# Gathers of cached values spread over a hybrid decoder's attention stage, and the output projection started without a stage barrier

## The edit

Each of the 112 pieces of sample work is put at step k * 160 // 112 in place of step k. The first four value and four key tiles are gathered at the end of the state-space stage, into buffers at an address fixed there, and later gathers run four tiles ahead. In the state-space stage two of TensorE's first input products come ahead of the products within a block. The barrier between attention and the output projection is gone: the last block's turn, the samples' last sums and their norm are called from within the projection's first rows. The projection has six row buffers, filled once the last key tile is reduced, and its small loads are issued during attention. TensorE's first products of a sample also wait for the turns already due (a shared PSUM bank).

```diff
+def pool_gather_v(g, T):
+    if T >= 4:
+        g.pool.wait_ge(g.v_done, T - 3)
+    g.pool.indirect_dma_start(out=g.vb[T % 4][:].rearrange("p a b -> p (a b)"), out_offset=None, in_=g.cache_v,
+                              in_offset=bass.IndirectOffsetOnAxis(ap=g.idx[:, T // 16, T % 16:T % 16 + 1], axis=0)).then_inc(g.v_in[T % 4], 16)
...
+        g.buf_at = up32(g.nc.sbuf_base)
+        g.kt = [at("s_kt%d" % j, [128, 4, 512], F32, g.buf_at + 8192 * j) for j in range(4)]
+        g.vb = [at("s_vb%d" % j, [128, 4, 512], BF16, g.buf_at + 32768 + 4096 * j) for j in range(4)]
...
         def pe_all():
-            pe_matrices()
+            pe_weights()
+            pe.wait_ge(s_wB, 8)
             pe_samples_in()
             pe.wait_ge(s_u8, 512)
-            pe.wait_ge(s_wB, 8)
-            pe_in(0)
+            pe_in(0), pe_in(1)
+            pe_within()
             for n in range(16):
-                if n < 15:
+                if 1 <= n < 15:
                     pe_in(n + 1)
                 if n == 1:
...
+            pool.wait_ge(s_py, 16)
+            pool.wait_ge(s_el, 8)
+            pool.wait_ge(s_h, 16)
+            for T in range(4):
+                pool_gather_v(g, T), pool_gather_k(g, 16 + T, g.kt)
+
         sp_load(), sp_out()
...
-        kt_ = [F("s_kt%d" % j, [128, 4, 512]) for j in range(4)]
-        vb_ = [F("s_vb%d" % j, [128, 4, 512], BF16) for j in range(4)]
+        kt_, vb_ = g.kt, g.vb
...
+        assert g.nc.sbuf_base <= g.buf_at, (g.nc.sbuf_base, g.buf_at)
+        g.sb("s_bufs", [128, (g.buf_at + 49152 - up32(g.nc.sbuf_base)) // 4], F32, st_)
+        osb = [F("osb%d" % j, [128, 8, 129]) for j in range(2)]
...
-        slot_of = dict(enumerate(ORDER))
+        slot_of = {k * len(STEPS) // len(ORDER): x for k, x in enumerate(ORDER)}
...
         def pool_params():
-            for T in range(3):
-                pool_gather_v(T), pool_gather_k(g, 16 + T, kt_)
             pool.memset(pdz[:], 0.0).then_inc(s_pm, 1)
...
-                if T + 3 < 64:
-                    pool_gather_k(g, T + 3, kt_)
+                if T + 4 < 64:
+                    pool_gather_k(g, T + 4, kt_)
             else:
                 if jj == 0 and s_:
                     pool.memset(pdz[:, :, :, s_ - 1], 0.0)._wait_ge(s_v, 16 * s_).then_inc(s_pm, 1)
-                if T + 3 < 64:
-                    pool_gather_v(T + 3)
+                if T + 4 < 64:
+                    pool_gather_v(g, T + 4)
...
+
+                turned = sum(l + 5 < m for l in last_m)
+                if turned:
+                    pe.wait_ge(s_mx, turned)
...
-                m = pe.matmul(pmx[0:NSC, h * 128:(h + 1) * 128], lhsT=idf[0:16, NSC * h:NSC * h + NSC], rhs=vall[:, h * 128:(h + 1) * 128],
+                m = pe.matmul(pso[0:NSC, h * 128:(h + 1) * 128], lhsT=idf[0:16, NSC * h:NSC * h + NSC], rhs=vall[:, h * 128:(h + 1) * 128],
...
                     pe_turn(last_m.index(m - 5), ob, 128)
-            pe_turn(15, ob, 128)
-            pe.wait_ge(s_mx, 16)
-            pe_pick()
-            pe_turn(16, sob, NSC)
+
+        def pe_end(k):
+
+            if k == 0:
+                pe_pick()
+            elif k == 1:
+                pe_turn(15, ob, 128)
+            elif k == 3:
+                pe_turn(16, sob, NSC)
...
-            act_store(15)
-            act_squares(16, osm, NSC)
-            act.activation(out=mixT[:, 0:4, SEQ:NCOL], in_=ptp[:, 0:16].rearrange("p (h s) -> p h s", s=NSC), func=AF.Copy)._wait_ge(s_tp, 17).then_inc(s_mx, 1)
...
+        def act_end(k):
+            if k == 0:
+                act_store(15)
+                act_squares(16, osm, NSC)
+            elif k == 2:
+                act.activation(out=mixT[:, 0:4, SEQ:NCOL], in_=ptp[:, 0:16].rearrange("p (h s) -> p h s", s=NSC), func=AF.Copy)._wait_ge(s_tp, 17).then_inc(s_mx, 1)
...
+            dve_mean(15, 128)
+
+        def dve_end(k):
+            if k == 1:
+                dve_mean(16, NSC)
+            elif k == 2:
+                dve_scale(16, osm, sob, NSC)
+            if k:
+                return
+            dve_scale(15, of, ob, 128)
...
-        g.stage_end()
+        g.pe_end, g.dve_end, g.act_end, g.mix_done, g.sums_out = pe_end, dve_end, act_end, s_mx, s_osb
+        g.att_top = g.nc.sbuf_base
...
-        xt = [at("oxt%d" % j, [128, D], F32, mT_at + 90272 - 16384 + 4096 * j) for j in range(3)]
-        xb = [at("oxb%d" % j, [128, D], BF16, mT_at + 90272 - 4096 + 2048 * j) for j in range(2)]
+
+        NX = 6
+        assert mT_at + 4096 <= g.buf_at and g.buf_at + 4096 * NX <= mT_at + 90272
+        xt = [at("oxt%d" % j, [128, D], F32, g.buf_at + 4096 * j) for j in range(NX)]
+        xb = [at("oxb%d" % j, [128, D], BF16, mT_at + 2048 * j) for j in range(2)]
...
+        def wait_out(e, i):
+
+            h, n = s_st[i % NX]
+            e.wait_ge(h, n + 16 * (i // NX + 1))
...
-            def load(i):
-                c0, n = TILES[i]
-                if i >= 3:
-                    sp.wait_ge(s_xb, i - 2)
-                    sp.wait_ge(s_st[i % 3], 16 * (i // 3))
-                sp.dma_start(out=xt[i % 3][:n, :], in_=g.xp[c0:c0 + n, :] if i < 16 else g.xs).then_inc(s_xt[i % 3], 16)
-            load(0), load(1)
             sp.dma_start(out=cvw[:], in_=g.convw).then_inc(s_par, 16)
             sp.dma_start(out=cvb[:], in_=g.convb).then_inc(s_par, 16)
             sp.dma_start(out=bufT[:], in_=g.sconv).then_inc(s_par, 16)
+
+            def load(i):
+                c0, n = TILES[i]
+                if i >= NX:
+                    sp.wait_ge(s_xb, i - NX + 1)
+                    wait_out(sp, i - NX)
+                sp.dma_start(out=xt[i % NX][:n, :], in_=g.xp[c0:c0 + n, :] if i < 16 else g.xs).then_inc(s_xt[i % NX][0], 16)
+            sp.wait_ge(g.k_red, 64)
+            for i in range(NX):
+                load(i)
             for i, (c0, n) in enumerate(TILES):
-                if i < 15:
-                    load(i + 2)
                 sp.wait_ge(s_x, i + 1)
-                sp.dma_start(out=g.xscr[c0:c0 + n, :], in_=xt[i % 3][:n, :]).then_inc(s_st[i % 3], 16)
+                sp.dma_start(out=g.xscr[c0:c0 + n, :], in_=xt[i % NX][:n, :]).then_inc(s_st[i % NX][0], 16)
+                if NX <= i + 4 < 17:
+                    load(i + 4)
...
+                    if i in (0, 12, 16):
+                        pe.wait_ge(g.mix_done, 15 + (i + 3) // 9)
+                    if i == 1:
+                        pe.wait_ge(g.sums_out, 48)
                     if i >= 2:
                         pe.wait_ge(s_x, i - 1)
                     for hf in range(2):
                         for kc in range(8):
                             m = pe.matmul(px[i % 2][:n, hf, :], lhsT=mixT[:, kc, c0:c0 + n], rhs=wob[:, kc, hf * 512:(hf + 1) * 512], start=(kc == 0), stop=(kc == 7))
                     m.then_inc(s_px, 1)
+                g.pe_end(i)
                 if i >= 2:
                     c0, n = TILES[i - 2]
...
-                    dve.wait_ge(s_xt[i % 3], 16 * (i // 3 + 1))
-                    dve.tensor_tensor(out=xt[i % 3][:n, :], in0=xt[i % 3][:n, :], in1=px[i % 2][:n, :, :].rearrange("p a b -> p (a b)"), op=ALU.add)._wait_ge(s_px, i + 1).then_inc(s_x, 1)
+                    wait_in(dve, i)
+                    dve.tensor_tensor(out=xt[i % NX][:n, :], in0=xt[i % NX][:n, :], in1=px[i % 2][:n, :, :].rearrange("p a b -> p (a b)"), op=ALU.add)._wait_ge(s_px, i + 1).then_inc(s_x, 1)
+                if i == 0:
+                    g.dve_end(0)
...
+                if i in (1, 2):
+                    g.dve_end(i)
...
+                g.act_end(i)
```

More of the change, by code:

```diff
@@ L82, in sample_setup @@
     g.k_in, g.k_idx, g.k_qscr, g.k_qb, g.k_prod, g.k_red = (g.sem("k_" + k) for k in ("in", "idx", "qscr", "qb", "prod", "red"))
+    g.v_in, g.v_done = [g.sem("v_in%d" % j) for j in range(4)], g.sem("v_done")
     g.k_kt = [g.sem("k_kt%d" % j) for j in range(4)]
@@ L168, in entry_stage @@
         s_vout, s_kout = ([g.sem("e_%s%d" % (k, j)) for j in range(2)] for k in ("vout", "kout"))
+        g.rows_in, g.rows_out = list(zip(s_xt, (96, 96, 80))), [(s_vout[0], 144), (s_vout[1], 128), (s_kout[0], 144)]
         out_n = lambda p: 16 * ((p - 2) // 2 + 1)
@@ L555, in ssm_stage @@
         etc, ets = F("etc", [128, 8, 256]), F("ets", [128, 8, 256])
+        assert g.nc.sbuf_base - g.buf_at >= 49152
         et1 = at("et1", [128, 4, 256], F32, g.top_at)
@@ L639, in act_weights, with pe_weights @@
                 act.activation(out=KK[:, 2 * k:2 * k + 2, :], in_=pkk[:], func=AF.Copy)._wait_ge(s_pkk, k + 1).then_inc(s_KK, 1)
-        def pe_matrices():
+        def pe_weights():
             pe.wait_ge(s_bT, 16)
@@ L651, in pe_matrices, with pe_within @@
                 t.then_inc(s_pT, 1)
+        def pe_within():
             pe.wait_ge(s_zero, 3)
@@ L952, in attn_stage @@
         eE = [F("eE%d" % j, [128, 512], BF16) for j in range(4)]
-        osb = [F("osb%d" % j, [128, 8, 129]) for j in range(2)]
```

(47 more changed lines are left out.)

## What the kernel has to compute

```python
def diff_attend(q, k, v, q_pos, k_pos, lam):
    s = jnp.einsum('bqhcd,bkhcd->bchqk', q.astype(jnp.float32), k.astype(jnp.float32)) * (ATT_HEAD_DIM ** -0.5)
    mask = k_pos[None, :] <= q_pos[:, None]
    s = jnp.where(mask, s, NEG_INF)
    p = jax.nn.softmax(s, axis=-1)
    pd = p[:, 0] - lam * p[:, 1]
    return jnp.einsum('bhqk,bkhe->bqhe', pd, v.astype(jnp.float32))

def decoder_layer(x, pos, attend, h0_re, h0_im, conv_buf, lambda_init, lw):
    hn = rmsnorm(x, lw['norm_mix'])
    proj = hn @ lw['w_in']                      # q | k | v | u
...
    o = attend(q, k, v, lam)
    o = rmsnorm(o, lw['subln_g'], SUBLN_EPS) * (1.0 - lambda_init)
    z, hT_re, hT_im = ssm_mixer(u, ...)         # state-space mixer, 32 groups
    x = x + jnp.concatenate([o, z], axis=-1) @ lw['w_o']
    f, new_buf = conv_ffn(rmsnorm(x, lw['norm_ffn']), conv_buf, lw['w_up'], lw['conv_w'], lw['conv_b'], lw['w_down'])
    return x + f, ...
...
        k_past = cache_k[i][page_table].reshape(Bs, past_len, N_ATT_HEADS, 2, ATT_HEAD_DIM)
        v_past = cache_v[i][page_table].reshape(Bs, past_len, N_ATT_HEADS, V_HEAD_DIM)
```

## The kernel as it stood

| what | before |
|---|---|
| time, median of 3 runs | 1498.47 us |
| profiled execution: its time | 1499.31 us |
| profiled execution: span of the slowest core, core 2 | 1497.7 us |
| TensorE busy | 1055.2 us (70%) |
| VectorE busy | 889.3 us (59%) |
| ScalarE busy | 548.0 us (37%) |
| GpSimd's gather queue, bytes moved | 124.79 MB |
| barrier after the state-space stage to the last attention product | about 405 to 854 us |
| up and down projection | 988 to 1497 us |

### Its profile

One profiled execution on the slowest core, in us unless ns is written; L12 is line 12 of the kernel. 1 busy time (PEld: TensorE's weight loads), 2 busy tenths in 40 slices (PEclk: granted clock), 3 DMA queues, 4 the chain that ended last, 5 costly groups with the idle time before them and its releaser, 6 DMA issues.

```text
span 1497.7 us, 18305 instructions; the slowest of 8 cores (1482.2 to 1497.7 us)
## 1 busy us (share of the span) xinstructions
PE 1055.2 (70%) x6114; PEld 522.7 (35%) x6152; DVE 889.3 (59%) x1258; ACT 548.0 (37%) x1115; POOL 357.1 (24%) x344
## 2 busy tenths in 40 slices
PE   1698933333446656566676637679999999999998
PEld 0244422221113222233224413334545454544443
DVE  3488896996458878799612115556666666632222
ACT  2366623321324334344348703223333333321111
POOL 1333232676235545565220000000010000000000
PEclk9899965555757776776689859989999999999999
DMA  7977514022399999999890045522244223013331
GB/s 128 254 224 242 200 39 102 0 57 62 43 216 256 254 239 259 248 251 255 170 153 1 1 99 172 174 95 50 50 74 76 50 50 63 1 59 113 112 113 57
DMA packets 68834, 189.58 MB, mean 127 GB/s; under 512 B 14548, under 2 KB 29396, under 8 KB 60552
## 3 DMA queue, kind: packets, MB, share of 16 engines
q0 software_dynamic: 30656, 124.79, 37.4%
q1 hardware_dynamic: 38088, 63.62, 13.7%
HBM read 216.49 MB, written 29.62 MB: 164 GB/s over the span
## 4 chain that ended last, share of the span: by engine, by line
PE 35%; DMA 27%; DVE 17%; issue 9%; ACT 5%; POOL 4%; SPq 2%; POOLq 1%; DVEq 0%; ACTq 0%
DMA s_kt<-cache_k,s_idx 15%; PE opx L1505 11%; PE opx L1432 9%; PE opx L1427 6%; DMA xscr<-oxt 5%; PE fpa L1427 3%; DMA xt<-xp 3%; DVE s_sc L121 2%; DMA s_vb<-cache_v,s_idx 2%; DVE s_kt L120 2%; ACT eE L1182 1%; DMA winb<-w_in 1%; DMA bufT<-sconv 1%; PE psS L1120 1%; ACT cbuf L1443 1%
## 5 line engine op out<-in xcount | busy, mean ns | idle before, releaser
L1182 ACT ACTIVATE eE<-psS 128x512 bf16<-128x512 f32 (+3 forms) x320 | 153.1, 532 | 129.2 <-PE psS L1126 62.2
L1432 PE MATMUL opx<-hn2T,wup 128*128 128x410 bf16 (+1 forms) x880 | 171.8, 337 | 13.7 <-DVE mT L1472 8.5
L1098 PE MATMUL s_pso<-s_vb,s_pdz 128*16 128x512 bf16 x256 | 92.1, 498 | 105.2 <-DMA s_vb<-cache_v,s_idx 96.7
L1505 PE MATMUL opx<-wdb,mT 128*128 128x512 bf16 (+1 forms) x733 | 162.4, 382 | 3.4 <-DVE mT L1472 2.7
L120 DVE TENSOR_TENSOR s_kt<-s_kt,s_qbc 128x2048 f32<-128x2048 f32 x48 | 109.9, 2289 | 48.4 <-DMA s_kt<-cache_k,s_idx 45.7
L1427 PE MATMUL opx<-hn2T,wup 128*128 128x412 bf16 (+1 forms) x592 | 116.7, 339 | 0.0
L1432 PEld LDWEIGHTS opx<-hn2T,wup 128*128 128x128 bf16 x880 | 79.7, 97 | 98.8 <-issue 44.7
L1138 PE MATMUL psO<-vA,eE 128*128 128x129 bf16 x1088 | 113.3, 258 | 0.4 <-ACT eE L1182 0.2
L1120 PE MATMUL psS<-qkT 64*128 64x512 bf16 (+3 forms) x320 | 70.6, 433 | 60.6 <-ACT eE L1182 42.9
L121 DVE TENSOR_REDUCE s_sc<-s_kt 128x32 f32<-128x2048 f32 x48 | 109.7, 2286 | 1.6
L1039 POOL DMA_INDIRECT s_vb<-cache_v,s_idx x64 | 87.7, 1371 | 86.7 <-PE s_pso L1098 69.2
(11 more groups left out here) (278 smaller groups left out, 1763.4 us busy)
## 6 DMA issues: line engine op xcount, KB each, us to landing
wup<-w_up POOLq DMA_DIRECT2D x22, 512.0 KB, 8.6
xt<-xp SPq DMA_DIRECT2D x16, 512.0 KB, 7.8
oxt<-xp SPq DMA_DIRECT2D x16, 512.0 KB, 4.5
xscr<-oxt SPq DMA_DIRECT2D x16, 512.0 KB, 5.3
dxt<-xscr SPq DMA_DIRECT2D x16, 512.0 KB, 3.3
o_yp<-dxt SPq DMA_DIRECT2D x16, 512.0 KB, 2.6
wdb<-w_down POOLq DMA_DIRECT2D x22, 256.0 KB, 11.0
winb<-w_in POOLq DMA_DIRECT2D x4, 1024.0 KB, 13.1
```

Source lines behind the costliest of these rows:

```text
L1098: m = pe.matmul(pso[:, :], lhsT=pdz[:, jj * 4 + t4].rearrange("p h s -> p (h s)"), rhs=vb_[T % 4][:, t4, :], start=(T == 0 and t4 == 0), s ...
L1182: act.activation(out=eE[i % 4][:, qlo:512], in_=psS[i % 3][:, qlo:512], func=AF.Exp, scale=0.125)._wait_ge(s_qk, i + 1).then_inc(s_ex, 1)
L1432: m = pe.matmul(pg[x % 2][:, :nb], lhsT=wup[1][w % 2][:, kc, k * 128:(k + 1) * 128], rhs=hn2T[:, kc, 2 + c0:2 + c0 + nb], start=(kc == 0), ...
L1505: m = pe.matmul(px[i % 2][:n, hf, :], lhsT=mT[:, fc, c0:c0 + n], rhs=wdb[:, fc, hf * 512:(hf + 1) * 512], start=(fc == 0), stop=(fc == NFC ...
```

## Timing with the edit

The edit saved 6.5% of the run time.

The changed kernel takes 1400.64 us, median of 4 runs, against 1497.28 us for the kernel before beside it; the ratio is 0.9348, 95% interval 0.9276 to 0.942, some 97 us. In a part of the executions the cores of one die show a lower clock and take longer (1471.94 us here); the medians contain them, the ratios are taken without them. The profiled execution of the changed kernel took 1395.3 us with a span of 1393.7 us on core 0; the eight cores lie between 1372.6 and 1393.7 us.

A forecast was written before the change was run, and what follows sets the result against it. The prediction took gathers on full DMA engines to bound attention until 786 us, then prompt work alone. Savings of 61 + 39 + 26 - 10 = 116 us gave 1382 us, range 1342 to 1428 us.

The forecast's parts named there:

- Attention: Attention stage: spreading prompt work beside the gathers, with eight gathers issued earlier, takes it from 456 to 395 us, 61 us saved.
- Eight gathers run before the stage: Ahead of attention: eight of 112 gathers, 3.4 us each, run earlier, so the 104 left need about 354 us.
- Hand-over: From last attention product to first row sum: without the barrier and a small load, 47 us become some 8, 39 saved.
- Rows: Output projection: six buffers end the wait for stores, 5.84 us a row becomes 4.3, 17 x 1.5 = 26 us saved.
- 10 us for a slower clock and collisions: Set against the gains: a slower clock where the projection begins and collisions of loads and stores, 10 us lost.
- The strongest way to a slower kernel: Attention: denser work keeps TensorE's clock low, the stage lasts 590 us, some 1575 us in all; slower had chance 0.02.

## Afterwards

### Why the prediction was right in its sum and wrong in some of its steps

The forecast was 1382 us, from 1342 to 1428; measured are 1400.64 us. The main cause of the gain is that the samples' 112 gathers and the prompt's work now lie beside each other over the whole of attention: with that alone undone the kernel took 1443.51 us, and attention took 422.3 us in place of 371.9. The rest comes from the hand-over to the output projection and from its row buffers.

- **Attention, forecast 61 us saved by spreading the samples' work and by gathers that run ahead of the stage.** It went from 439.5 to 371.9 us between its first and last product (mean of the cores), 67.6 us saved. The mechanism was the one forecast: the DMA engines stood empty in attention's last 75 us before (share 0.01) and are used at 0.92 in its last 50 us now. VectorE, forecast to be nearly full, is busy 85 to 89 of 100 us. The spread alone brings 50 of these microseconds.
- **Eight gathers run before the stage: 3.4 us each, 27 us taken off attention at no cost elsewhere.** This is the step that failed. The gathers are issued while the state-space stage reads its output back from HBM. That read-back landed in 3.1 us before and in 20.0 us now, and the gate's first product waits for it: 34.8 us of waiting on core 0 against 12.1 on core 2 before. Between the last product ahead of the gate and the gate's first 22.3 us are lost. With the gathers issued only once the read-back had landed, the wait was 12.1 us again and the kernel took 1382.74 us, by the ratios to the kernel before 16 us less (13 by the profiles). With the gathers behind the barrier attention started 23.1 us earlier and took 20.1 us longer, so they are worth 20 us to it and not 27. So what the early gathers win in attention, the stage ahead of it pays.
- **Hand-over, forecast 39 us saved.** From last attention product to first row sum the time fell from 46.9 to 5.9 us, 41.0 saved; the amount was right. The reasons given, the barrier and a small load that the sum waits for, cover 31.9 of them. A barrier put back into the changed kernel cost 18.1 us there; some 9 us of it are the wait for GpSimd. The other two parts are differences between profiles and no run isolated them: 9.1 us for the last block's turn and the samples' sums, now drawn into the projection's rows, which the forecast left out, and 13.8 for the small loads. Those took 17.9 us to land behind two row loads and beside four weight loads of 512 KB, and 3.3 us where they were issued ahead of both, even behind a barrier.
- **Rows, forecast 26 us saved at 4.3 us each.** From first to last row sum it is 82.5 us before and 65.7 now, 16.8 saved, though the new pace was 4.1 us a row. What was mis-sized is the pace before: 5.84 us was read in the middle of the stage, while over all 16 intervals it was 82.5 / 16 = 5.2 us. With three buffers and their order of loads and stores put back the kernel took 1423.69 us, and rows came 5.8 us apart, again at the pace of the store: so that mechanism was right.
- **10 us for a slower clock and collisions.** At the projection's start no slower clock shows: the granted clock is 0.96 over the rows on core 0, near the upper level. A slower start did exist in the kernel with its barrier (0.73 in its first 15 us, from 880 us on core 2) and went with it. Collisions of loads are real on some cores; row sums waited 7.3 us for loads on core 0, none on core 1.
- **The early first products** were not in the forecast. The state-space stage's last output product starts 4.6 us earlier. No run undid that alone, so the link is only argued.
- **The strongest way to a slower kernel**, a clock that stays at its lower level through denser work, did not come: it rose from 0.70 to between 0.76 and 0.79 in attention's middle.

Summed by the points in time: -4.6 + 22.3 + 1.0 - 67.6 - 41.0 - 16.8 - 0.2 = -106.9 us at the start of the up projection, as a mean of the cores. The profiled spans of the slowest cores differ by 1497.7 - 1393.7 = 104.0 us, and the medians of the runs by 97; what makes up this difference is not located. That the forecast came within 19 us is in part luck. The 22.3 us lost ahead of the gate and the 9.2 us too much for the rows were made up for, in most, by 10 us set aside for a slower clock and collisions, 6.6 us more in attention, 4.6 ahead of it in the state-space stage and 2.0 at the hand-over.

Why the read-back is so slow beside the gathers is not settled by the runs. In the changed kernel's window from 360 to 400 us the gathers' queue moved 6.29 MB in 1152 packets of the profile's count (5.5 KB each) and SyncE's queue 1.14 MB in 2160 (0.5 KB each), while the DMA engines were busy nearly throughout. The Trainium skill ("DMA: Bandwidth & Descriptors", section "Queues, rings and completion order") says that each DMA engine takes turns between the queues that have work, a packet at a time. The trace is in line with it and does not show the turns themselves: small loads that take turns with large transfers would land late, and here they landed after 20.0 us in place of 3.1. How many of the profile's packets make up one turn no run shows, so this stays an inference.

### What to carry to other kernels

Where a stage has a stretch with a full DMA share and one with an empty share, spread the transfers over both. A prefetch ahead of a barrier isn't free: look for small transfers on the critical path in its window and release it once they have landed (here that one wait is worth 13 to 16 us). Issue small loads ahead of large ones; for this only landing times speak here. Before a barrier is put up or taken out, look for the engine that arrives last: here it was GpSimd. When the pace of a stage is taken from a row, check it against the stage's whole length.

### What the runs showed that was not expected

- The stop at the barrier is a wait for GpSimd. With a barrier between attention and the projection, in the kernel before and in both runs that put one back, VectorE goes on 9.4 us after GpSimd's last computation ended, on every core (9.35 to 9.37 us). Leaving SyncE out of it changes the hand-over by 1.6 us only (22.4 against 24.0).
- The stop also costs clock: TensorE's granted clock was 0.50 while it stood idle and 0.66 in the 6 us after, where 16 products took 5.28 us in place of 3.45.
- Loads of 1 KB (the samples' read-back) took 22.4 us to land beside the gathers, as long as those of 64 KB (20.0): here a small size did not make a load land early.
- Moving the gathers behind one conflict made the next one longer: attention's mask load, already waited for at 12.5 us on core 2, was waited for 24.0 us on core 6 once the gathers overlapped with it.
